# Absolute values taken block by block, logarithms of both heads in a row, keys rotated earlier, norm and turning of the round before later

### What does this kernel compute?

```python
# stick-breaking attention, 8 heads of 64
z = einsum(q, k) * scale
log_beta = log_sigmoid(z)
log_one_minus = where(causal, log_sigmoid(-z), 0)
rest = cumsum(log_one_minus, reverse=True) - log_one_minus
a = where(causal, exp(log_beta + rest), 0)
out = einsum(a, v)

# differential attention, 4 heads, 2 maps of 64 each; the first 16 of the 64 are rotated by the position
q, k = apply_partial_rotary(q, cos, sin), apply_partial_rotary(k, cos, sin)
p = softmax(mask(einsum(q, k) * scale))
o = einsum(p[0] - lam * p[1], v)
o = o * rsqrt(mean(o * o) + eps) * g * (1 - lambda_init)
```

### Which lines change?

ScalarE takes the absolute values of both heads block by block, after the copies of each block from PSUM, into `soft_log[0]` and `softplus[1]`; then it runs both exponentials, and then both logarithms. VectorE finishes the rotation of the keys (j = 1) ahead of `add_softplus(0)`, and splits the softplus of head 1 around the first two additions. The second split of the rotated operands and the norm of the round before (`norm_heads`) stand between the additions of the two heads; TensorE turns the normed heads after the last block of sums of the next round, and VectorE evicts them after the last addition. The loop over rounds is turned: the first `stick_part` stands ahead of it.

```diff
@@ -210,6 +210,8 @@
 
         sb_lo = [at_offset(f"sb_lo{j}", [P, T], F32R, region_b_at + 4 * (soft_log_at + CAUSAL + j * T)) for j in range(2)]
         assert 2 * T <= CAUSAL
+
+        exp_in = [soft_log[0], softplus[1]]
 
         mergedT_hi = at_offset("mergedT_hi", [P, FT, T], F32R, region_b_at)
         mergedT_lo = at_offset("mergedT_lo", [P, FT, T], F32R, region_b_at + 4 * FT * T)
@@ -903,12 +905,15 @@
                     pe.wait_ge(o_split, NB)
                     branch_matmuls(0, 0)
 
+                    turn_normed(i)
+
+            def turn_normed(i):
                 pe.wait_ge(normed_ready, i + 1)
                 for t in range(NT):
                     mm = pe.transpose(TURN[0][:, t * P:(t + 1) * P], df_on[:, t * P:(t + 1) * P], ident)
                 mm.then_inc(turned, 1)
 
-            def stick_part(i):
+            def stick_part(i, normed=None):
 
                 stick_block(i, 0, 0)
                 stick_block(i, 0, 1)
@@ -922,17 +927,20 @@
                 project(i, 11)
                 stick_block(i, 1, 2)
                 stick_block(i, 1, 3)
-                stick_sum(i)
+                if normed is not None:
+                    turn_normed(normed)
 
             for u in range(4):
                 project(0, u)
             pe.wait_ge(const_loaded, 16 * CONST_LOADS)
             pe.wait_ge(sums_ready, 1)
             opening(0)
+            stick_part(0)
             with pe.Fori(0, ROUNDS - 1) as i:
-                stick_part(i)
+                stick_sum(i)
                 softmax_part(i, True)
-            stick_part(ROUNDS - 1)
+                stick_part(i + 1, i)
+            stick_sum(ROUNDS - 1)
             softmax_part(ROUNDS - 1, False)
 
 
@@ -1144,15 +1152,24 @@
                     act.wait_ge(z_ready, i * 2 * NT + 2 * kb + a + 1)
                     act.activation(sb_aT[a][:, OFF[kb]:OFF[kb] + WIDTH[kb]], SOFT[a][:, 0:WIDTH[kb]],
                                    ACT.Copy).then_inc(z_copied, 1)
-
-            def softlog(i, a):
-
-                act.wait_ge(z_copied, i * 2 * NT + 2 * (NT - 1) + a + 1 + 2)
-                act.activation(soft_log[a], sb_aT[a], ACT.Abs).then_inc(act_step, steps.add())
+                act.wait_ge(z_copied, i * 2 * NT + 2 * kb + 2 + 2)
+                for a in range(2):
+                    c = slice(OFF[kb], OFF[kb] + WIDTH[kb])
+                    ins = act.activation(exp_in[a][:, c], sb_aT[a][:, c], ACT.Abs)
+                if kb == NT - 1:
+                    ins.then_inc(act_step, steps.add())
+
+            def softlogs():
+
                 act.wait_ge(act_step, steps.value())
-                act.activation(soft_log[a], soft_log[a], ACT.Exp, scale=-1.0).then_inc(act_step, steps.add())
+                for a in range(2):
+                    act.activation(exp_in[a], exp_in[a], ACT.Exp, scale=-1.0).then_inc(act_step, steps.add())
+                    if a == 0:
+                        first = steps.value()
+                act.wait_ge(act_step, first)
+                act.activation(soft_log[0], exp_in[0], ACT.Ln, bias=one).then_inc(softlog_ready, 1)
                 act.wait_ge(act_step, steps.value())
-                act.activation(soft_log[a], soft_log[a], ACT.Ln, bias=one).then_inc(softlog_ready, 1)
+                act.activation(soft_log[1], exp_in[1], ACT.Ln, bias=one).then_inc(softlog_ready, 1)
 
             def stick_weights(i, a, kb):
                 n = a * NT + kb
@@ -1171,7 +1188,6 @@
                                accum_out=expsum[:, c:c + 1]).then_inc(score_used, 1)
 
             def round_(i, ahead):
-                softlog(i, 1)
                 round_df(i, 0)
                 round_df(i, 1)
                 for kb in range(NT):
@@ -1191,7 +1207,7 @@
                 if ahead:
                     for kb in range(NT):
                         save_z(i + 1, kb)
-                    softlog(i + 1, 0)
+                    softlogs()
                 else:
                     act.activation(ln_warm[:, :], one, ACT.Ln)
                 act.wait_ge(df_out_done, i * NT + NT)
@@ -1220,9 +1236,9 @@
             act.activation(rope_cos, rope_k, ACT.Sin).then_inc(sines_ready, 1)
             act.wait_ge(lam_ready, 1)
             act.activation(lam_e[:, :], lam_s[:, :], ACT.Exp).then_inc(lam_exp, 1)
-            softlog(0, 0)
+            softlogs()
             with act.Fori(0, ROUNDS - 1) as i:
-                steps.enter(i, 4 + 2)
+                steps.enter(i, 3 + 2)
                 round_(i, True)
                 steps.leave(ROUNDS - 1)
             round_(ROUNDS - 1, False)
@@ -1404,10 +1420,11 @@
                 then(dve.stream_shuffle(df_turned[j], df_raw[j], PARTNER))
                 then(dve.tensor_tensor(df_turned[j], df_turned[j], rope_sin, ALU.mult))
 
-            def add_turned(j):
-                raw = df_raw[j]
-                then(dve.tensor_tensor(raw, raw, rope_cos, ALU.mult))
-                dve.tensor_tensor(raw, raw, df_turned[j], ALU.add).then_inc(roped, 1)
+            def by_cosine(j):
+                then(dve.tensor_tensor(df_raw[j], df_raw[j], rope_cos, ALU.mult))
+
+            def sum_turned(j):
+                dve.tensor_tensor(df_raw[j], df_raw[j], df_turned[j], ALU.add).then_inc(roped, 1)
 
             def rest_of_df(i, j):
                 dve.wait_ge(df_rounded, i * 2 + j + 1)
@@ -1535,38 +1552,42 @@
                                   df_rms[:, :].unsqueeze(2).to_broadcast([P, NT, P]), ALU.mult).then_inc(normed_ready, 1)
 
             def opening(i, normed=None):
-                add_turned(0)
+                by_cosine(0)
                 if normed is not None:
                     unit(i, 5)
+                evicted(i, DFK)
+                sum_turned(0)
+                swap_halves(1)
+                by_cosine(1)
+                sum_turned(1)
                 add_softplus(i, 0)
                 round_softplus(0)
                 rest_of_softplus(0)
-                evicted(i, DFK)
                 unit(i, 6)
-                if normed is not None:
-                    norm_heads(normed)
-                swap_halves(1)
+
+            def stick_part(i, normed=None):
+                add_softplus(i, 1)
                 unit(i, 7)
-
-            def stick_part(i):
-                add_softplus(i, 1)
+                round_softplus(1)
                 add_z(i, 0, 0)
                 add_z(i, 0, 1)
                 unit(i, 8)
-                round_softplus(1)
                 rest_of_softplus(1)
-                add_turned(1)
                 unit(i, 9)
                 add_z(i, 0, 2)
                 add_z(i, 0, 3)
                 rest_of_df(i, 0)
+                rest_of_df(i, 1)
+                if normed is not None:
+                    norm_heads(normed)
                 unit(i, 10)
                 add_z(i, 1, 0)
                 add_z(i, 1, 1)
                 unit(i, 11)
                 add_z(i, 1, 2)
                 add_z(i, 1, 3)
-                rest_of_df(i, 1)
+                if normed is not None:
+                    turned_heads(normed)
 
             def softmax_part(i, ahead):
                 def fill(u):
@@ -1598,12 +1619,14 @@
                     opening(i + 1, i)
                 else:
                     norm_heads(i)
+                    turned_heads(i)
+                    dve.wait_ge(turned_copied, ROUNDS * (2 * NT + 1))
+                    split_last(1, 1)
+
+            def turned_heads(i):
                 dve.wait_ge(turned, (i + 1) * (2 * NT + 1))
                 dve.tensor_scalar(o_branch[:, 1, at_round(i), :], TURN[0][:, :].rearrange("p (o t) -> p o t", o=1),
                                   df_g8[:, :], None, ALU.mult).then_inc(turned_copied, 1)
-                if not ahead:
-                    dve.wait_ge(turned_copied, ROUNDS * (2 * NT + 1))
-                    split_last(1, 1)
 
             def split_last(n, b):
 
```

### What does the profiler show before the change?

How to read it: one execution, slowest core, us unless ns; L and a number is a source line. 1 busy time by engine, 2 the same in 40 slices (tenths; PEclk the granted TensorE clock), 3 DMA queues, 4 the chain that set the end, 5 groups by cost and what they waited for, 6 DMA issues and landing times.

```text
span 1921.7 us, 18118 instructions
## 1 busy us (share of the span) xinstructions
PE 1647.6 (86%) x5264; PEld 910.3 (47%) x5264; DVE 1280.2 (67%) x3065; ACT 513.1 (27%) x1285; POOL 884.0 (46%) x718
## 2 busy tenths in 40 slices
PE   8798898899998898888898798789789878887776
PEld 6686776788886443333333233333333333333322
DVE  8756656623338777667776676776667776777767
ACT  3443434311112232222222232222222222222222
POOL 4343527577766444434444433443444344334341
PEclk9899999999999999999999999999999999999999
DMA  6111111223336999999999999999999999999995
GB/s 223 45 62 59 66 46 57 93 100 115 131 129 263 422 419 423 422 423 423 422 424 422 423 423 423 419 423 423 417 410 423 422 420 421 411 423 416 417 413 237
DMA packets 94252, 602.99 MB, mean 314 GB/s; under 512 B 10720, under 2 KB 12128, under 8 KB 27232
## 3 DMA queue, kind: packets, MB, share of 16 engines
q0 software_dynamic: 73728, 536.90, 67.2%
q1 hardware_dynamic: 20448, 65.21, 9.5%
HBM read 599.97 MB, written 2.10 MB: 313 GB/s over the span
## 4 chain that ended last, share of the span: by engine, by line
DMA 43%; PE 35%; DVE 11%; issue 6%; ACT 3%; POOL 1%; SPq 0%; DVEq 0%; POOLq 0%; ACTq 0%
DMA region_a<-in_uv,ids 31%; PE bank L1086 11%; DMA rows_m<-in_uv,ids 6%; PE bank L673 6%; PE bank L675 5%; PE bank L674 5%; DMA rows_x<-in_uv,ids 5%; DVE region_a L1898 2%; PE bank L1057 2%; ACT region_b L1323 1%; PE bank L717 1%; POOL region_a L591 1%; PE bank L745 1%; DVE region_b L1496 1%; PE bank L985 1%
## 5 line engine op out<-in xcount | busy, mean ns | idle before, releaser
L1086 PE MATMUL bank<-region_a,region_b 128*128 128x512 f32 x1360 | 652.3, 619 | 133.1 <-ACT region_b L1323 132.5
L591 POOL DMA_INDIRECT region_a<-in_uv,ids x340 | 359.1, 1056 | 492.2 <-PE bank L1086 413.0
L1898 DVE CUSTOM_DVE_ANT_0 region_a<-region_a,oT 128x1024 f32<-128x1024 f32 x340 | 416.4, 1227 | 227.4 <-DMA region_a<-in_uv,ids 226.5
L1086 PEld LDWEIGHTS bank<-region_a,region_b 128*128 128x128 f32 x1360 | 254.6, 195 | 503.3 <-issue 263.8
L1323 ACT ACTIVATE region_b<-const,act_w 128x128 f32<-128x128 f32 x510 | 176.8, 394 | 815.3 <-DVE act_w L1833 815.3
L1086 PE MATMUL bank<-rows_x,region_b 128*128 128x512 f32 x344 | 173.5, 640 | 46.7 <-ACT region_b L1323 46.7
L1086 PE MATMUL bank<-rows_m,region_b 128*128 128x512 f32 x344 | 169.7, 630 | 28.8 <-ACT region_b L1323 28.7
L673 PE MATMUL bank<-xT_hi,w_hi 128*128 128x512 f32 x416 | 168.8, 406 | 7.9 <-DVE xT_lo L1430 6.2
L536 POOL TENSOR_SCALAR w_hi<-region_a 128x1024 fp32r<-128x1024 f32 x63 | 72.4, 1149 | 222.4 <-PE bank L675 179.9
L675 PE MATMUL bank<-xT_hi,w_lo 128*128 128x512 f32 x416 | 163.9, 394 | 0.0
L674 PE MATMUL bank<-xT_lo,w_hi 128*128 128x512 f32 x416 | 163.6, 393 | 0.0
(11 more groups left out here) (255 smaller groups left out, 2110.5 us busy)
## 6 DMA issues: line engine op xcount, KB each, us to landing
region_a<-in_w_mix SPq DMA_DIRECT2D x35, 512.0 KB, 3.2
region_a<-in_w_gate SPq DMA_DIRECT2D x24, 512.0 KB, 5.8
region_b<-in_w_query SPq DMA_DIRECT2D x8, 1024.0 KB, 9.0
region_a<-in_w_out SPq DMA_DIRECT2D x15, 512.0 KB, 3.3
region_b<-in_w_br SPq DMA_DIRECT2D x24, 256.0 KB, 2.6
region_a<-in_uv,ids POOLq DMA_INDIRECT x340, 18.2
region_b<-in_xT SPq DMA_DIRECT2D x8, 256.0 KB, 5.7
region_a<-in_x SPq DMA_DIRECT2D x2, 1024.0 KB, 7.4
```

The lines of the kernel that those rows point to most:

```text
L591: pool.indirect_dma_start(row_slot(n), None, uv_d, bass.IndirectOffsetOnAxis(ap=ids[:, t, e:e + 1], axis=0)).then_inc(row_loaded[n % RING] ...
L1086: mm = pe.matmul(VSUM[t % 2][c][:, :], diag[:, n % RING, :], row_slot(n)[:, D + c * 512:D + (c + 1) * 512], start=(e == 0), stop=(e == TOP ...
L1898: ins = dve.tensor_tensor_reduce(row_slot(n)[:, 0:D], row_slot(n)[:, 0:D], x1[:, t, :], 1.0, 0.0, ALU.mult, ALU.add, hid[:, t, e:e + 1])
```

### What were the times without the change?

| what | value |
|---|---|
| median of three runs | 1923.54 us (1921.9 to 1925.91) |
| profiled execution, its own time | 1923.67 us |
| span of the profiled execution | 1921.7 us |
| mean granted clock of TensorE | 0.962 |
| PE busy, whole span | 1647.6 us (86%) |
| DVE busy, whole span | 1280.2 us (67%) |
| ACT busy, whole span | 513.1 us (27%) |
| POOL busy, whole span | 884.0 us (46%) |
| PE busy in 206 to 268 us, one round | 53.32 of 62 us |
| DVE, ACT, POOL busy in the same stretch | 37.30, 28.54, 25.87 us |

### What was expected?

The prediction took TensorE to bound the rounds, idle only where sums wait for VectorE. Of 8 us per round it counted 5.7 gained, 17 in rounds 1 to 3: 1923.5 less 17 gives 1906.5 us, range 1898 to 1914.

### Faster or slower?

Change in run time: -0.46%.

The changed kernel took 1913.99 us (median of five runs, 1913.24 to 1916.09) against 1923.54 (also of five runs, 1920.88 to 1925.91): a ratio of 0.9954, with a 95% interval of 0.9944 to 0.9965. It is faster, by 9.55 us; the prediction had 17.

A forecast was written before the change was run, and what follows sets the result against it.

The forecast's parts named there:

- what comes back: Opening: rotation outlasts its gap by about 1 us; norm and splits before head 1's additions: TensorE waits 1 to 3 us.
- moving the rotation of the keys: Rotation's end, 1.52 and 2.71 us, precedes head 1's awaited addition; moving it before head 0's softplus removes that delay.
- The reason with two parts: Before head 1's first block, VectorE is late from head 1's logarithm ending at 226.46 and the key rotation's end.
- second reason for VectorE's lateness: Head 1's logarithm ends only at 226.46; the change was to end it some 7 us earlier.
- The step that failed: Before head 0's softplus, the four rotation steps may outlast VectorE's gap by about 1 us.
- 5.7 us of the 8 lost there: Per round, 6 us of waiting and 2 of slow products are lost; 5.7 counted as gained, 17 in rounds 1 to 3.
- Round 0 was to give nothing: Round 0: its 8.2 us wait for head 0's softplus grows by about the 2 us its later wait loses.
- The prediction's way to a slower end: Rotation delays head 0's softplus 3 us in all four rounds, 6 us waits move behind norm: about 1932 us; slower 0.03.
- carried the gain on to the end unchanged: After the rounds, TensorE's path goes on to the end, so the whole 17 us comes off 1923.5 us.

### Why was the prediction right about the rotation and wrong about what comes back?

**The cause.** The time came from moving the rotation of the keys out of the stretch between the two heads' first blocks of sums, as predicted. In the kernel before, TensorE waited there for about 6 us in each of rounds 1 to 3 for VectorE's addition, and the blocks behind the wait ran slowly, at a granted clock of 0.50 (1.2 of 2.4 GHz). With only the rotation moved, the kernel before took 1914.92 us (ratio 0.9953), as much as the whole change brings (1913.99 us, 0.9954); with only the rotation put back, the changed kernel took 1919.99 us (0.9983). The new order around head 1's softplus was not taken out by itself, but the kernel with the rotation alone lacks it and gains as much.

**The reason with two parts.** The prediction gave a second reason for VectorE's lateness, head 1's logarithm that ended late. This was wrong. With ScalarE's order of before put back, the changed kernel took 1912.66 us (ratio 0.9948). VectorE comes to that logarithm 0.67 us after it is ready even then. That a result is ready 7 us earlier is worth nothing if the engine that takes it up is busy until later; in the kernel before, too, VectorE had idled only 0.63 us in front of it:

```profile
226.49 2.73 DVE L1496 SCALAR_TENSOR_TENSOR region_b<-region_b 128x1280 f32<-128x1280 f32 x1 [0.63 <-ACT region_b L1155]
```

**The step that failed.** The prediction let the rotation outlast the gap in VectorE's work, in front of head 0's softplus, by about 1 us and named no wait of TensorE for that in rounds 1 to 3; it placed what comes back, 1 to 3 us of waiting, behind head 1's blocks. It came back in front of head 0's, as a wait of 2.73 us, with slow products behind it. The rotation ended 1.5 us after head 0's logarithm, which is near what was said; of this, 1.4 us went to one multiplication, which took 2.12 us beside a split on GpSimd where the same form takes 0.69. But the three steps of the softplus behind it, slipping later, took 7.57 us where they had taken 4.60 before (217.04 to 221.64), and TensorE, ready at 217.1, waited 2.73 us and ran the blocks behind the wait slowly, at a granted clock of 0.50: the first product took 0.79 us, where it had taken 0.48. The profile before showed the danger in the same line that the prediction used as a price, an addition of 2.71 us where the same form takes 0.69; it was put down as the price of one place and not as something that the softplus could meet as well, once it slipped.

The two engines' timelines after the change, GpSimd's and then the step of VectorE:

```profile
211.83 1.36 POOL L538 TENSOR_SCALAR w_hi<-region_a 128x1024 fp32r<-128x1024 f32 x1 [1.56 <-PE bank L677]
213.27 3.52 POOL L541 TENSOR_TENSOR w_lo<-region_a,w_hi 128x1024 fp32r<-128x1024 f32 x1
...
214.56 2.91 DVE L1516 CAST softplus_hi<-region_b 128x1280 fp32r<-128x1280 f32 x1
```

The cast began at 214.56 while GpSimd's instruction ran to 216.79, and ended 0.68 us after it; the same cast took 0.83 us in the kernel before. With GpSimd's low parts of the projection weights made for one column in 1024 only, the three steps took 4.62 us, that multiplication 0.69, the wait vanished from rounds 1 to 3, and one execution took 1892.02 us. That VectorE's instruction ends one short run after GpSimd's agrees with the Trainium skill, "SBUF — State Buffer", section "Who interferes with whom": the pair of ports that the two engines share is an exclusive lock, held for a whole instruction. By the same rule GpSimd's 3.52 us would hold a wait too: VectorE's instruction ahead of the cast ran to 214.53, and from there GpSimd needed 2.26 us, near the 2.40 that it took alone in the kernel before.

**The sum, step by step.** A steady round was to gain 5.7 us of the 8 lost there, 6 of waiting and 2 of slow products; it gained 3.3 (81.94 to 78.66 us from copy to copy), and the three gained 10.5 against 17. The first line is of the kernel before, from the copy of round 1 to that of round 2; the second is of the changed kernel, from the copy of round 0 to that of round 1 (busy times of PE, PEld, DVE, ACT and POOL, then the granted clock):

```profile
167.04:248.98 81.94, 73.12 (x416) 59.95 (x416) 48.51 (x75) 33.22 (x69) 34.52 (x18) 0.96 0.17 58
```

```profile
82.16:160.24 78.08, 71.40 (x416) 57.90 (x416) 50.42 (x74) 31.32 (x73) 34.86 (x18) 1.00 0.19 64
```

In the stretch after, from round 1 to round 2, TensorE was busy for 74.03 us at a clock of 0.96. So the slow products were not won in rounds 2 and 3: TensorE idles 4.2 us less there than before and is busy 0.9 us more. They were won in round 1, but that round is only 0.58 us shorter than the next, as TensorE then waits 1.76 us for an eviction. The norm and both splits of the rotated operands were to cost a wait of 1 to 3 us behind head 1's blocks; the additions cost TensorE 0.3 us in all rounds together, and the eviction in front of the last transposes 0.4.

Round 0 was to give nothing and gave about 2.5 us (the copy came 3.0 us earlier, of which 0.5 were there before the change acts). Its wait for head 0's softplus grew by 2.0 us and its later wait of 1.9 us went, both as predicted. What was left out is TensorE's speed behind the waits: from the first block to the copy its 114 products took 17.09 us in place of 19.70, at a granted clock of 0.87 in place of 0.75. That the total came as near as it did is partly luck, since this gain, which was not foreseen, stands against the smaller one of rounds 1 to 3. The prediction's way to a slower end was added up wrongly as well: 3 us in each of four rounds would give 1935.5 us, not about 1932.

**After the rounds.** The prediction carried the gain on to the end unchanged. Of the 13.45 us that the rounds were ahead at the last copy, 10.7 were left at the first gather. TensorE's busy time in between is the same (254.72 and 254.94 us); its waits are 2.6 us longer. The largest part is the wait for the last round's probabilities, before and after:

```profile
PE bank L792 <- DVE region_b L1522: 1.8, 2, 1.2
```

```profile
PE bank L794 <- DVE region_b L1539: 4.0, 3, 1.6
```

There GpSimd, which had split the outputs of the earlier rounds from 320.85 us on, 9.9 us ahead of the last copy, now begins at 315.46, 1.8 us ahead of it, so that more of VectorE's steps run beside its splits. That this is the cause is not shown: with the rotation, the norm and the turning all put back, the splits began 4.7 us ahead of the last copy, and that wait was longer still, 5.7 us. That the norm's later place causes it isn't borne out either: with the norm and the turning put back that wait was 2.7 us, but the stretch took 264.45 us, as long as after the change. The cause stays open.

**The norm and the turning.** Their move is worth nothing on top of the rotation's (1912.63 us with them put back). It would have been worth 0.35% without it: the ratio is 0.9983 with only the rotation back and 1.0018 with these back as well. Both moves empty the same stretch of VectorE's work, between the first blocks of the two heads. Once TensorE no longer waits in it, the next limit is head 0's softplus, and emptying the stretch further brings nothing. In round 0 there is no norm of a round before, so this move could not stand in for the rotation's: with the rotation back the output of round 0 came at 86.56 us instead of 82.16, later even than the 85.15 of the kernel before.

### What carries over to other kernels?

When work is moved into an engine's gap, follow the chain that starts at the end of that gap as well: here 1.5 us of overrun moved a chain of 4.6 us beside another engine's instruction, where it became 7.6 us, and nearly half of the expected gain was gone. Before a result is made ready earlier, look at what its consumer was doing at the old time: an idle time of 0.63 us in front of it bounds the gain. Where several parts of a change empty the same stretch, their gains do not add up; put each back alone, and two together, before saying which one brought the time.

### What did the runs show of the hardware?

That GpSimd's splits cost the rounds so much was not expected. With the low parts of the projection weights all but left out, a steady round fell from 78.66 to 71.98 us, although GpSimd was busy for only 34.57 us of the round and no wait of TensorE for it stands in the profile of the rounds. This is one execution. The two stretches, from copy to copy, after the change and with less splitting (the busy times are in the order PE, PEld, DVE, ACT, POOL, with the granted clock behind them):

```profile
160.24:238.90 78.66, 74.03 (x416) 60.61 (x416) 50.79 (x75) 31.32 (x73) 34.57 (x18) 0.96 0.18 60
```

```profile
148.52:220.50 71.98, 70.33 (x416) 57.84 (x416) 41.56 (x75) 31.43 (x73) 12.98 (x18) 1.00 0.20 66
```

VectorE's busy time falls by 9.2 us with the same 75 instructions: the time that it is held up is counted as busy. TensorE's falls by 3.7 us with the same 416 products, and the granted clock is 1.00 in place of 0.96; without the wait in front of head 0's blocks, the slow products behind it are gone as well.
